# A counted loop of VectorE clearings on the four cores that have no share of the work

### Which function is being tuned?

```python
xn = rms_norm(h, norm_pre_mix)
q, k, v, gb, gc, hc = split_proj(xn @ w_in)
a = swa(q, k, v, attn_sinks, bias)          # banded attention, or one step on the caches
c = gb * causal_conv(gc * hc, conv_w)
h = h + rms_norm(concatenate([a, c]) @ w_out, norm_post_mix)
f = rms_norm(h, norm_pre_ffn)
h = h + rms_norm((silu(f @ w_gate) * (f @ w_up)) @ w_down, norm_post_ffn)
```

### What does the change do?

On the cores that don't work, VectorE clears `part_a0` 170 times in a counted loop, and drains after each clearing. Nothing reads what it writes, and the working cores run the loop no time.

```diff
+TURNS = 170
...
                     nc.vector.scalar_tensor_tensor(out=y_sb[:, g], in0=zg[:, g], scalar=scale_of(N_Y, g), in1=hp[:, g],
                                                    op0=ALU.mult, op1=ALU.add).then_inc(y_ready, 1)
+            with dve.If(dve.partition_id() % STEP != WORKING):
+                with dve.Fori(0, TURNS):
+                    nc.vector.memset(part_a0[:], 0.0)
+                    nc.vector.drain()
```

### What does the profiler show before the change?

How to read it: one execution, slowest core, us unless ns; L and a number is a source line. 1 busy time by engine, 2 the same in 40 slices (tenths; PEclk the granted TensorE clock), 3 DMA queues, 4 the chain that set the end, 5 groups by cost and what they waited for, 6 DMA issues and landing times.

```text
span 540.2 us, 11489 instructions; the slowest of 8 cores (7.1 to 540.2 us)
## 1 busy us (share of the span) xinstructions
PE 499.0 (92%) x5351; PEld 185.1 (34%) x5351; DVE 325.7 (60%) x234; ACT 49.6 (9%) x129; POOL 15.2 (3%) x29
## 2 busy tenths in 40 slices
PE   4799999999999999998898796999999999999995
PEld 3453356656532333222232121224443332222221
DVE  1021004403982478499386718948879599999953
ACT  3102012400200230100010010001010010000001
POOL 3000140000100000000000000000000000000000
PEclk9989999999999999999898988899999999999998
DMA  7999999999999979999999988788999999999911
GB/s 287 420 428 395 340 396 420 426 343 331 343 395 422 400 300 420 426 426 425 420 377 370 372 311 285 284 334 323 407 409 424 428 427 428 426 428 428 420 64 59
DMA packets 16367, 199.48 MB, mean 369 GB/s; under 512 B 2043, under 2 KB 2253, under 8 KB 3392
## 3 DMA queue, kind: packets, MB, share of 16 engines
q1 hardware_dynamic: 15120, 195.57, 89.9%
q0 software_dynamic: 1056, 2.96, 1.5%
q10 hardware_dynamic: 144, 0.22, 0.1%
HBM read 197.24 MB, written 1.50 MB: 368 GB/s over the span
## 4 chain that ended last, share of the span: by engine, by line
PE 52%; DMA 37%; DVE 6%; issue 3%; SPq 1%; ACT 0%
PE ps L632 40%; DMA ring<-in_weights 37%; PE ps L627 5%; DVE part_b L889 4%; PE ps L592 2%; PE ps L546 2%; DVE part_b L886 1%; DVE part_a L889 1%; SPq L350 1%; PE ps L783 0%; PE ps L767 0%; PE ps L772 0%; PE ps L603 0%; PE ps L746 0%; DVE y_sb L1028 0%
## 5 line engine op out<-in xcount | busy, mean ns | idle before, releaser
L632 PE MATMUL ps<-ring,xf 128*32 128x512 f32 (+1 forms) x1976 | 208.1, 575 | 16.9 <-DMA ring<-in_weights 16.1
L632 PEld LDWEIGHTS ps<-ring,xf 128*32 128x32 f32 x1976 | 62.2, 112 | 155.9 <-issue 123.0
L632 PE MATMUL ps<-ring,h_op 128*32 128x512 f32 x896 | 100.4, 594 | 6.7 <-DMA ring<-in_weights 6.7
L632 PE MATMUL ps<-ring,xt 128*32 128x256 f32 x1536 | 88.1, 385 | 4.1 <-DMA ring<-in_weights 4.1
L889 DVE SCALAR_TENSOR_TENSOR part_b<-ring,h_op,part_b 128x2048 f32<-128x2048 f32 x38 | 87.1, 2348 | 3.3 <-DMA ring<-in_weights 3.3
L889 DVE SCALAR_TENSOR_TENSOR part_a<-ring,xf,part_a 128x2048 f32<-128x2048 f32 (+1 forms) x36 | 75.7, 2167 | 2.9 <-DMA ring<-in_weights 2.9
L889 DVE SCALAR_TENSOR_TENSOR part_b<-ring,xf,part_b 128x2048 f32<-128x2048 f32 (+1 forms) x34 | 71.4, 2157 | 7.9 <-DMA ring<-in_weights 7.8
L632 PEld LDWEIGHTS ps<-ring,xt 128*32 128x32 f32 x1536 | 49.4, 111 | 39.2 <-DMA ring<-in_weights 6.0
L632 PEld LDWEIGHTS ps<-ring,h_op 128*32 128x32 f32 x896 | 27.2, 110 | 77.6 <-issue 55.2
L632 PE MATMUL ps<-ring,mix 128*32 128x512 f32 x336 | 37.0, 593 | 0.0
L627 PE MATMUL ps<-ring,xt 128*32 128x512 f32 x224 | 28.1, 595 | 0.0
(11 more groups left out here) (141 smaller groups left out, 179.6 us busy)
## 6 DMA issues: line engine op xcount, KB each, us to landing
ring<-in_weights SPq DMA_DIRECT2D x76, 2048.0 KB, 27.9
ring<-in_narrow SPq DMA_DIRECT2D x16, 1536.0 KB, 21.2
ring<-in_weights SPq DMA_DIRECT2D x8, 1024.0 KB, 15.6
x_q<-in_x_in SPq DMA_DIRECT2D x1, 1024.0 KB, 19.2
x_q<-in_x_in SPq DMA_DIRECT2D x1, 768.0 KB, 5.1
bias<-bias_rows POOLq DMA_DIRECT2D x2, 384.0 KB, 11.6
gain<-in_gains POOLq DMA_DIRECT2D x1, 768.0 KB, 21.8
out_y_q<-y_sb SPq DMA_DIRECT2D x3, 256.0 KB, 2.0
```

Of the source, the lines that this page charges most:

```text
L632: mm = nc.tensor.matmul(acc(s_, g)[GN * j:GN * j + GN], operand(s_, g, k), slot_of(c)[:, at:at + n], start=opens, stop=k == last and not ( ...
```

### How fast was the old version?

| What | Before |
|---|---|
| median of 3 runs | 540.78 us (539.49 to 543.56) |
| the profiled execution's own time | 542.01 us |
| span of its slowest core, core 1 | 540.2 us |
| spans of cores 3 and 5 | 507.5 and 506.7 us |
| busy on core 1: PE, DVE, ACT, POOL | 499.0, 325.7, 49.6, 15.2 us |
| chain that ended last on core 1: PE, DMA, DVE | 52%, 37%, 6% |
| mean DMA rate on core 1 | 369 GB/s |

### Did it help?

Faster: a run takes 5.5% less time than it did.

The kernel takes 510.76 us (510.64 to 511.01, 4 runs) instead of 540.24 us: 0.9451 of the time before, 95% interval 0.9412 to 0.949. The chip has a second, slower state, and ratios here compare executions outside it alone, so they can differ a little from the quotient of two medians. The four working cores are now alike.

A forecast was written before the change was run, and what follows sets the result against it. The prediction took disturbed core 1 to bound the kernel before; with the disturbance delayed past the end, an undisturbed core's 509.0 us plus 1.8 us to execution time gives 511 us, between 506 and 542 us.

The forecast's parts named there:

- the delay: On core 1, its reads were taken from some 240 us after core 0's end, a fixed time after that end.
- the cost of a turn: In the idle cores' loop, a clearing costs at most 2.348 us; 170 are 399 us, so they end near 406 us.
- the quick case: Clearings on idle cores run at twice the speed; the disturbance then starts near 450 us and costs a few us.
- which core is hit: Core 1's weight reads are disturbed by what follows the end of core 0, its idle neighbour.
- The sum: An undisturbed working core's span of 509.0 us plus 1.8 us from span to execution time gives 511 us.
- The prediction's theory: Host or runtime work after core 0's end disturbs core 1's reads; if unrelated to that end, the time stays 541 us.
- the strongest way to slower: On idle cores, a turn costs much more than its clearing: at 3.3 us they end at 568 us and set the time.

### Why was the prediction right?

It had 511 us and 510.76 us was measured. The mechanism it bet on, a disturbance that follows an idle core's end, is what the runs show. Four of its steps missed: the delay, the cost of a turn, the price of the quick case, and which core is hit. The first two partly cancelled, and that they didn't reach the sum is in part luck.

- **The main cause.** Before, one of the four working cores spanned 540.2 us and the others 507 to 509 us, because its weight transfers were disturbed after an idle core of the chip had ended. The loop keeps the idle cores from ending until 447 us, 45 us ahead of the last weight packet of core 1 (492.1 us), and no transfer was late any more. With the loop on core 0 alone the kernel took 510.65 us; with it on the other three idle cores and not on core 0, 544.11 us, as without any loop on that chip (544.25 us).
- **The sum.** The prediction took the span of an undisturbed core, 509.0 us, and 1.8 us from a span to the execution's time. Measured: a slowest span of 509.1 us and 510.84 us for that execution.
- **What held it off.** The prediction's theory hangs on the time of the end alone. With 1045 turns that clear one element each, VectorE busy for 61.7 us instead of 300.1, and core 0 ending at the same 447 us, the kernel took 511.25 us.
- **The step "some 240 us after its idle neighbour had ended": wrong.** I read the start off TensorE's first stalls. The times from issue to landing show it by 117 us, about 100 to 110 us after core 0's end. With core 0's end at 14.9 us it lay 104 to 113 us behind, with 113.9 us 91 to 99 us, and with 220.6 us 74 to 82 us. Two chunks a transfer into 14 slots hid the rest. The delay isn't fixed: it was shorter with the ends at 114 and 221 us. Each core's times count from its own first instruction, and the offset between cores isn't in these rows. With the shortest delay seen, 447 + 74 = 521 us is still after the last weights (492.1 us) and the end at 509 us, so the error did no harm here. A delay shorter still with an end at 447 us isn't excluded, as only 45 us of transfers were left to show it.
- **The step "a clearing should cost at most 2.348 us, 170 of them 399 us": wrong as a bound on the loop.** The clearing takes 1.765 us, but the turn has 0.80 us more, which I had named only as the strongest way to slower. The idle cores ended at 447 and not 406 us, 62 us ahead of the working ones. Had they ended at the predicted 406 us, delays of 74 to 113 us would put the start from 480 to 519 us, in the worse case 12 us ahead of the last weights. The long turn made up for part of the wrong delay, and that is luck.
- **The quick case was mispriced.** The prediction said that idle cores ending at half that time would cost a few us. With core 0 ending at 220.6 us the kernel took 548.5 us (one run), 38 us over 511. With an end at 113.9 us it took 557.72 us, more than the 544.25 us without any loop on that chip. The gain isn't in proportion to the turns: the disturbance must fall behind the end.
- **The neighbour.** The prediction put it on core 0 and core 1. On one chip that held in every disturbed run. On another chip core 3 was the long one (539.7 to 541.7 us), and with the even cores working and the odd ones ending at 7 us three or four were long, one of them hit only at some 354 to 361 us. That no fixed time after an end covers.

A rule of the Trainium skill bears on how the loss travels: "DMA: Bandwidth & Descriptors", section "Why a DMA increments its semaphore by 16 and not by 1", has a transfer's engines finish independently and the data as landed only with the last of them. The traces agree: for transfers issued from 250 us on a landing took 38.1 us before and 14.0 after, while core 1's total rate before, 422 GB/s from 250 to 260 us, had hardly changed, and with core 0's end at 113.9 us the weight packets ran one at a time, at a DMA share of 0.06, for the last 18 us.

What stays open is what the disturbance is, and why it can come in a second or a late bout. It brings no packet into the working core's own queues (16,367 packets and 199.48 MB before and after). That the host or the runtime makes it is an inference from its coming after a core's end; the recording that gives each core's span and clock could do work then too, and no run tells these apart. That one DMA engine is behind is shown by the single packets at the end of the weights; that the same engine was the slow one all along is inferred. A number of turns whose end would put the start just ahead of the kernel's end wasn't tried.

### What carries over to other kernels?

Look at the spans of all cores first: if cores with the same work differ by 6%, the slowest core's chain shows what it waits for, not why. A core that ends early isn't free for the others: either give it work, or hold its end until the working cores are nearly through, and check that every idle core then ends less than the delay (here 74 us was the least seen, with an end at 221 us or earlier) ahead of the last transfers; a hold that is too short can cost more than none. Date a disturbance of a buffered stream by its transfers' time from issue to landing, not by the first stall of the engine that reads the buffer.

### What did the runs show of the hardware?

- The end of an idle core was followed, 74 to 113 us later, by slower weight transfers on a working core. The cost on one chip, over the 511 us of the undisturbed kernel, was 33 us with an end at 7 us, 47 us at 114 us, and 38 us at 221 us (one run).
- The slowed transfers end with one DMA engine behind the other fifteen: the weight packets ran one at a time for the last 8 us with an end at 7 us, 18 us at 114 us and 24 us at 221 us, and not at all in the undisturbed kernel.
- Even and odd cores aren't alike under it: on the same chip, with the odd cores working one was long (540 to 542 us), with the even ones three or four (up to 581.5 us). "DMA: Bandwidth & Descriptors" of the Trainium skill, section "iDMA fabric — 4 AXI ports for 8 engines, asymmetric across TPBs", has GpSimd's own reads of HBM slow the load stream of the even core of a pair and not that of the odd one. No run here has such reads, so it is no account of the loss here; the direction is the same, while here an odd core was hit too.
- A turn of a counted loop on VectorE with one clearing and a drain took 0.80 us more than a clearing of 128x2048 float32 (1.765 us), but 0.417 us in all with a clearing of one element (0.059 us). So the turn's overhead isn't a constant: 0.80 us behind the large clearing, 0.36 us behind the small one.
